# Weights of an eight-core decoder block: input and MLP maps stored in blocks, and the first two requests reordered

**Profile.** One profiled execution on the slowest core, in us unless ns is written; L12 is line 12 of the kernel. 1 busy time (PEld: TensorE's weight loads), 2 busy tenths in 40 slices (PEclk: granted clock), 3 DMA queues, 4 the chain that ended last, 5 costly groups with the idle time before them and its releaser, 6 DMA issues.

```text
span 1034.6 us, 16437 instructions; the slowest of 8 cores (1026.4 to 1034.6 us)
## 1 busy us (share of the span) xinstructions
PE 956.2 (92%) x5417; PEld 510.3 (49%) x5498; DVE 594.9 (58%) x821; ACT 356.4 (34%) x628; POOL 57.9 (6%) x65
## 2 busy tenths in 40 slices
PE   1278999999998899999999989999999999999997
PEld 1134787757685544444444434444444444444443
DVE  3148715668776744444456735748384757566487
ACT  3147616854576622222222422030302021111343
POOL 2011112010100100000000100000000000000000
PEclk9678999999998999999999999999999999999999
DMA  9647434131412496012067780040505050500034
GB/s 239 188 128 179 63 41 63 22 63 21 57 19 37 54 254 80 1 21 31 12 149 172 99 131 1 4 79 1 82 1 82 1 82 1 82 1 1 10 154 163
DMA packets 64016, 74.13 MB, mean 72 GB/s; under 512 B 19904, under 2 KB 48704, under 8 KB 63936
## 3 DMA queue, kind: packets, MB, share of 16 engines
q0 software_dynamic: 36704, 32.18, 22.9%
q1 hardware_dynamic: 27232, 40.90, 13.1%
HBM read 92.67 MB, written 8.39 MB: 98 GB/s over the span
## 4 chain that ended last, share of the span: by engine, by line
PE 85%; DMA 6%; issue 3%; DVE 3%; ACT 2%; DVEq 0%; POOL 0%; ACTq 0%; SPq 0%; POOLq 0%
PE psf L409 62%; PE psf L453 9%; PE psf L457 6%; DMA arena<-w_in 3%; PE psf L464 3%; DMA arena<-arena 2%; PE psf L487 1%; PE psf L535 1%; PE psf L529 1%; PE psf L567 1%; ACT arena L728 1%; DVE arena L970 1%; PE psf L549 1%; DVE arena L950 1%; PE psf L599 1%
## 5 line engine op out<-in xcount | busy, mean ns | idle before, releaser
L409 PE MATMUL psf<-arena 128*128 128x512 bf16 x3010 | 661.3, 380 | 6.9 <-DMA arena<-arena 3.6
L409 PEld LDWEIGHTS psf<-arena 128*128 128x128 bf16 x3072 | 300.7, 98 | 367.2 <-issue 6.2
L840 ACT ACTIVATE arena<-psf 128x512 f32<-128x512 f32 x128 | 76.4, 597 | 314.3 <-PE psf L409 314.3
L1029 DVE SCALAR_TENSOR_TENSOR arena<-psf,arena 128x512 f32<-128x512 f32 x224 | 166.9, 750 | 30.3 <-PE psf L409 11.5
L1017 DVE SCALAR_TENSOR_TENSOR arena<-psf,arena 128x512 bf16<-128x512 f32 x128 | 88.5, 691 | 140.3 <-ACT arena L840 140.3
L453 PE MATMUL psf<-arena 128*128 128x512 bf16 (+1 forms) x461 | 117.0, 394 | 25.5 <-DMA arena<-w_in 18.3
L987 DVE TENSOR_TENSOR arena<-psf,arena 128x512 f32<-128x512 f32 x64 | 44.3, 692 | 97.2 <-PE psf L409 97.2
L453 PEld LDWEIGHTS psf<-arena 128*128 128x128 bf16 x480 | 46.8, 102 | 72.0 <-issue 33.8
L802 ACT ACTIVATE arena<-arena 128x512 bf16<-128x512 f32 (+1 forms) x98 | 60.2, 620 | 63.2 <-DVE arena L950 32.9
L825 ACT ACTIVATE arena<-psf 128x512 f32<-128x512 f32 x64 | 38.1, 597 | 123.5 <-PE psf L409 123.5
L457 PE MATMUL psf<-arena 128*128 128x256 bf16 x552 | 65.9, 273 | 0.0
(11 more groups left out here) (69 smaller groups left out, 501.3 us busy)
## 6 DMA issues: line engine op xcount, KB each, us to landing
arena<-xh SPq DMA_DIRECT2D x48, 512.0 KB, 13.4
arena<-w_m POOLq DMA_DIRECT2D x16, 1024.0 KB, 14.9
arena<-w_in POOLq DMA_DIRECT2D x20, 512.0 KB, 9.2
y<-arena SPq DMA_DIRECT2D x16, 512.0 KB, 2.7
arena<-w_out POOLq DMA_DIRECT2D x1, 2048.0 KB, 24.9
arena<-btab SPq DMA_DIRECT2D x3, 512.0 KB, 3.6
arena<-w_po POOLq DMA_DIRECT2D x4, 384.0 KB, 9.2
arena<-gmix_b SPq DMA_DIRECT2D x1, 512.0 KB, 9.6
```

Of the source, the lines that this page charges most:

```text
L409: inst = pe.matmul(o, lhsT=l, rhs=r, start=i == 0, stop=i == len(pairs) - 1)
L840: act.activation(out=rtmp[no % 2], in_=w512(ps), func=AF.Relu).then_inc(relu_done, 1)
L1029: dve.scalar_tensor_tensor(out=hbuf[s][:, hs], in0=w512(full(dve, key)), scalar=r2[:, s:s + 1], in1=hbuf[s][:, hs], op0=ALU.mult, op1=ALU. ...
```

**Old kernel.**

| what | value |
|---|---|
| median of 3 executions | 1036.34 us (1033.24 to 1116.61) |
| the profiled execution: its time | 1036.13 us |
| its span, slowest core (core 6) | 1034.6 us |
| spans of the 8 cores | 1026.4 to 1034.6 us |
| TensorE matmuls busy | 956.2 us (92%) |
| VectorE busy | 594.9 us (58%) |
| ScalarE busy | 356.4 us (34%) |
| GpSimd busy | 57.9 us (6%) |
| chain that ended last: TensorE, DMA, issue, VectorE | 85%, 6%, 3%, 3% |
| TensorE busy in 40 slices of the span | 1278999999998899999999989999999999999997 |
| DMA busy in 40 slices | 9647434131412496012067780040505050500034 |

**Reference program.**

```python
u = _rmsnorm(h, norm_mix_g[l])                      # h: 16384 x 1024, float32
z = jnp.einsum('bsd,dn->bsn', u, w_in[l])           # 1024 -> 5120
q, k, v, pz, ga, gp = jnp.split(z, offs, axis=-1)   # 768, 768, 768, 768, 1024, 1024
a = _attention_branch(q, k, v).astype(dt)           # 3 groups of 4 heads, dilation 1, 4, 16, 129 keys each
p = _pool_branch(pz, w_pool_grp[l], pool_scale[l])  # trailing means over 2, 4, 8, 16 tokens, mapped per group
merged = (jax.nn.sigmoid(ga) * jnp.einsum('bsc,cd->bsd', a, w_att_out[l])
          + jax.nn.sigmoid(gp) * jnp.einsum('bsc,cd->bsd', p, w_pool_out[l]))
h = h + jnp.einsum('bsd,de->bse', merged, w_out[l])
m = _rmsnorm(h, norm_mlp_g[l])
hid = jnp.square(jax.nn.relu(jnp.einsum('bsd,df->bsf', m, w_mlp_in[l])))   # 1024 -> 4096
h = h + jnp.einsum('bsf,fd->bsd', hid, w_mlp_out[l])                       # 4096 -> 1024
return _rmsnorm(h, norm_final_g)
```

**Modification.** The host stores the input map as 20 blocks (one per request of 256 columns) and each MLP map as 8 blocks, so that in a request each partition reads one contiguous piece: 8 KB of the input map, 16 KB of an MLP map. Before, a partition read eight pieces of 1 KB, eight of 2 KB (first MLP map) or four of 4 KB (second). The bytes, the places in SBUF and the matmuls are the same. Besides, the keys' weights (`k2`, the first request) no longer wait for the first input tile, and the queries' (`q2`, the second) wait for the fourth.

```diff
+W_IN = [name for name in W_ORDER if name[:2] != "po"]
+
+def w_in_col(name):
+    if name[:2] == "pz":
+        return 2304 + 256 * int(name[2])
+    if name[0] == "g":
+        return (3072 if name[:2] == "ga" else 4096) + 256 * int(name[2])
+    return W_COL[name[0]] + 256 * int(name[1])
...
-    w_in = dram("w_in", [1024, 5120])
+    w_in = dram("w_in", [len(W_IN) * 128, 2048])
-    w_m1 = dram("w_m1", [1024, 4096])
-    w_m2 = dram("w_m2", [4096, 1024])
+    w_m1 = dram("w_m1", [NFG * 128, 4096])
+    w_m2 = dram("w_m2", [NFG * 128, 4096])
...
-        w_in_v = w_in.rearrange("(k p) n -> p k n", p=128)
+        w_in_v = w_in.rearrange("(b p) (k n) -> p b k n", p=128, k=8)
-        w_m1_v = w_m1.rearrange("(k p) n -> p k n", p=128)
-        w_m2_v = w_m2.rearrange("(k p) n -> p k n", p=128)
+        w_m1_v = w_m1.rearrange("(b p) (k n) -> p b k n", p=128, k=8)
+        w_m2_v = w_m2.rearrange("(b p) (k n) -> p b k n", p=128, k=4)
...
-                pool.dma_start(out=w_at[name], in_=w_in_v[:, :, col:col + 256]).then_inc(w_ready[i % NSLOT], 16)
+                pool.dma_start(out=w_at[name], in_=w_in_v[:, W_IN.index(name)]).then_inc(w_ready[i % NSLOT], 16)
...
             pool.dma_start(out=ident_b, in_=ident_d).then_inc(ident_in, 16)
-            pool.wait_ge(x_in[0], 16)
             weights(0)
+            pool.wait_ge(x_in[3], 16)
             weights(1)
             zero_rows(2)
...
-                pool.dma_start(out=w1, in_=w_m1_v[:, :, fg * 512:(fg + 1) * 512]).then_inc(d_ready[0][fg % 3], 16)
+                pool.dma_start(out=w1, in_=w_m1_v[:, fg]).then_inc(d_ready[0][fg % 3], 16)
...
-                pool.dma_start(out=w2, in_=w_m2_v[:, 4 * fg:4 * fg + 4, :]).then_inc(d_ready[1][fg % 3], 16)
+                pool.dma_start(out=w2, in_=w_m2_v[:, fg]).then_inc(d_ready[1][fg % 3], 16)
```

More of the change, by code:

```diff
@@ L1211, in host_inputs, with blocks_of @@
     x2 = np.asarray(x, f)[0]
+    def blocks_of(w, k, parts):
+        return np.ascontiguousarray(np.concatenate([p.reshape(k, 128, -1).transpose(1, 0, 2).reshape(128, -1) for p in parts(np.asarray(w, f)[0])]))
     common = {
-        "w_in": np.ascontiguousarray(np.asarray(w_in, f)[0]),
+        "w_in": blocks_of(w_in, 8, lambda w: [w[:, w_in_col(name):w_in_col(name) + 256] for name in W_IN]),
         "w_att": np.ascontiguousarray(np.asarray(w_att_out, f)[0]),
@@ L1217, in host_inputs @@
         "w_out": np.ascontiguousarray(np.asarray(w_out, f)[0]),
-        "w_m1": np.ascontiguousarray(np.asarray(w_mlp_in, f)[0]),
-        "w_m2": np.ascontiguousarray(np.asarray(w_mlp_out, f)[0]),
+        "w_m1": blocks_of(w_mlp_in, 8, lambda w: [w[:, 512 * b:512 * b + 512] for b in range(NFG)]),
+        "w_m2": blocks_of(w_mlp_out, 4, lambda w: [w[512 * b:512 * b + 512] for b in range(NFG)]),
         "gmix_b": np.ascontiguousarray(np.broadcast_to(np.asarray(norm_mix_g, f)[0], (128, 1024))),
```

**Forecast.** The prediction took TensorE, 92% busy, to bound the kernel once the input stage runs. An earlier queries' chain (14 to 15 us) and faster matmuls (1 to 2 us) gave 1036 - 16 = 1020 us, range 1013 to 1028.

**After the run.** Change in run time: -0.46%.

| | before | after |
|---|---|---|
| median | 1036.04 us (6 executions) | 1030.73 us (6 executions) |
| ratio, 95% interval | | 0.9954, 0.994 to 0.9969 |
| profiled execution: time, span, slowest core | 1036.13, 1034.6 us, core 6 | 1030.31, 1028.8 us, core 5 |

The kernel became 0.46% faster, some 5 us, where 16 us had been forecast.

The account below looks back on a forecast made before the run.

Parts of the forecast that it names:

- weights bound the start: First 50 us: TensorE waits 18.3 us for weights, 7.1 us for the keys' and 11.2 us for the queries'.
- The 290 GB/s: Until 43 us: the DMA moves some 290 GB/s, which the weights, in pieces of 1 KB, share with the input tiles.
- the queries' chain would start near 28.5 us: Input stage: queries' weights land near 28 us, their chain starts near 28.5 instead of 42.9 us, saving 14 to 15 us.
- the keys' chain, forecast for 24 us: Input stage: the fourth tile's last copy ends near 24 us, and the keys' chain runs from 24 to 28 us.
- The price: Input tiles: the fourth tile, squared at 14.6 us before, comes some 3 us later, near 18 us.
- 9 to 10 had been forecast: Queries' weights, asked for at 18 us: about 8 us with half of the engines, plus 1 to 2 us latency.
- another 1 to 2 us would come from matmuls at full rate: At 46 to 81 us: matmuls at half rate (427 ns) may warm a little earlier, gaining 1 to 2 us.
- the MLP maps' layout is worth nothing: MLP weights: no other wait for weights is listed, so the maps' new layout should be worth nothing directly.

**Why the prediction was right about the start and wrong about the sum.**

**The main cause.** The input map's long pieces gained some 15 us at the start: that layout alone made the kernel 1.4% faster (1019.07 us beside 1033.22). The MLP maps' long pieces lost most of it again: with them put back into rows, and the rest of the change kept, the kernel took 1019.13 us beside 1034.78 (1.5% faster), where the whole change is only 0.46% faster. The loss is one wait. The last DMA transpose of the MLP's input goes out together with four requests for MLP weights; it took 21.5 us in their company before and 29.0 us after, and TensorE waited for it 3.6 us before and 11.2 us after. With those requests held until the transpose had landed, it took 3.0 us, the wait was gone and the kernel took 1016.5 us (1.8% faster).

**That weights bound the start: right.** TensorE waited 18.3 us for two requests of weights before, and not at all after on the slowest core (0.6 and 1.3 us on two others). The 290 GB/s that the forecast read for the time until 43 us is 276 from 12 to 43 us; nothing hangs on it.

**That the queries' chain would start near 28.5 us: right.** It started at 29.5 us instead of 42.9, 13.4 us earlier where 14 to 15 had been forecast; the keys' chain, forecast for 24 us, started at 24.1. The price, input tiles that come later because the weights now share the engines with them, was also as forecast: the fourth tile was squared at 17.4 us instead of 14.6. The queries' weights took 11.5 us where 9 to 10 had been forecast.

**That another 1 to 2 us would come from matmuls at full rate: right, at another place.** It was forecast for 46 to 81 us and came in the queries' chain itself: its matmuls took 0.24 us each instead of 0.43. TensorE had waited 1.2 us between 20.9 and 29.5 us after the change, and 18.3 us between 20.3 and 42.9 us before. Its granted clock was 1.00 (2.4 GHz) from 30 to 32 us after, while the rest of the queries' chain ran, and 0.50 (1.2 GHz) from 43 to 46 us before, for the same chain. The stage's gain was 14.9 us in all, against the 16 forecast.

**That the MLP maps' layout is worth nothing, since no other wait for weights is listed: wrong, and this is the step that failed.** The list of waits before had a wait of 3.6 us for a transfer from SBUF to SBUF, and the chain of waits showed that this transfer took 21.5 us, while the median of the sixteen was 3.1. It was already being held up by the MLP weights, of which four requests (8 MB to read) go out within 3 us of it. The forecast put the effect of longer pieces there at nothing; it was 7.6 us of waiting on the slowest core, and 9.8 to 11.5 us on the four cores that had not waited before. The question asked was who waits for weights; the question to ask was also who shares the engines with them. With the MLP maps' layout alone, tried on the kernel before, the wait grew to between 9.4 and 20.0 us and the kernel became 1.3% slower (two executions). With the whole change but the MLP pieces kept short by a gap of 64 bytes, in the same blocks, the transpose took 19.8 us and the kernel 1019.76 us: it is the length of the pieces, and not where they lie.

How it adds up, the slowest core before against the slowest after: 14.9 us gained at the start; 11.2 - 3.6 = 7.6 us lost in the wait; and some 1.3 us lost behind it, since TensorE, after its longer idle time, ran 13 matmuls at 427 ns instead of 7 before it was at full rate again (14.9 - 7.6 - 1.3 = 6.0; the spans differ by 5.8). These are two different cores, 6 and 5. Taken core by core, the start gained 12.4 to 16.2 us, and the cores that had not waited for the last transpose before lost most in it: two of them became slower (1026.4 to 1028.7 and 1026.7 to 1028.8 us). The metric follows the slowest core, and the slowest before was the one that already waited 3.6 us.

TensorE's granted clock in the stretches from 580, 590 and 600 us, after the change: busy us, clock, DMA share, GB/s.

```profile
580.00:590.00 10.00, 6.20 (x29) 0.96 1.05 171
590.00:600.00 10.00, 2.62 (x7) 0.50 0.65 107
600.00:610.00 10.00, 10.00 (x41) 0.85 0.00 0
```

The granted clock falls to 0.50 (1.2 GHz) after TensorE has stood idle and comes back within the next stretch.

**Why long pieces hold the transpose up.** The transpose is made of packets of some 250 bytes. In the 28.97 us that it took after the change, all 4.19 MB of the four requests were written beside 1,118 packets of its queue (some belong to the transpose before it), 3.7 KB for each; with the MLP maps in rows, over 20.78 us, 2.39 MB beside 1,097, 2.2 KB for each. The ratio of the two is 1.7, that of the times 1.4, for the weights also moved faster (145 and 115 GB/s written). So with long pieces the short transfer landed only when all four long ones had been moved, and with short pieces while 1.8 MB of them were still to come. The Trainium skill, "DMA: Bandwidth & Descriptors", section "Queues, rings and completion order", says that each DMA engine takes turns between the queues that have work, and changes over only at the end of a packet. By that rule a neighbour with long packets takes more of each turn, and the traces agree in the direction. They don't show equal turns in the packets that the profile counts: for 1,118 packets of the transpose's queue there were 576 of the weights after the change, and for 1,097 there were 1,854 with the maps in rows. That a packet of the profile is one turn is not shown, and how the engines divide their turns is open; what is shown is that the pieces' length decides.

**Which part of the change made the gain.** The forecast didn't separate layout from order. The order alone gained 0.2% (1030.95 us beside 1033.22), because in pieces of 1 KB the queries' weights still took 24 us; the layout alone gained as much as both. The blocks also put the input map's pieces elsewhere in DRAM. For the MLP maps the gap showed that this isn't what counts; for the input map no run separates it from the pieces' length.

**What to carry to other kernels.**

In this kernel the length of a request's pieces changed how it fared against other requests under way: lengthen them where the request is awaited (the queries' weights took 35 us to landing, 15 with the layout alone and 11.5 with the new order too), and not where it is early and something short is awaited beside it (a transpose of 3 us became one of 29). Before calling a faster transfer free, look in the chain of waits for any DMA far above the median of its kind, and see what else was under way. A bulk request that nobody needs yet is best made to wait for the short one: here that gave 1016.5 us, and short pieces 1019.1 us.

**What the runs showed of the hardware that wasn't expected.**

- A DMA transpose of a 128x1024 bf16 tile took 3.1 us with no load beside it, 17.3 to 21.5 us (eight cores, before) beside four casting loads of 2 MB in pieces of 2 and 4 KB, and 27.3 to 29.4 us (eight cores, after) beside the same loads in pieces of 16 KB. With the MLP maps' layout alone one core reached 37.8 us.
- A gap of 64 bytes between the MLP maps' pieces, with nothing else changed, brought the transpose from 29.0 to 19.8 us and the kernel from 0.46% to 1.42% faster than before.
- GpSimd's issue of a casting load fell from 0.88 us (0.76 for pieces of 4 KB) to 0.53 us with the long pieces.
- The casting queue needed 22.9% of 16 engines' span for 32.18 MB in 36,704 packets and 19.5% in 8,544: long pieces save engine time too, some 237 and 201 us.
